# One root and reciprocal for all key norms, decays first, and six modulation chunks laid between them

**Profiler page.** One profiled execution on the slowest core, in us unless ns is written; L12 is line 12 of the kernel. 1 busy time (PEld: TensorE's weight loads), 2 busy tenths in 40 slices (PEclk: granted clock), 3 DMA queues, 4 the chain that ended last, 5 costly groups with the idle time before them and its releaser, 6 DMA issues.

```text
span 2624.4 us, 49132 instructions
## 1 busy us (share of the span) xinstructions
PE 2262.4 (86%) x20274; PEld 1704.3 (65%) x20274; DVE 1145.7 (44%) x1911; ACT 718.0 (27%) x1274; POOL 351.7 (13%) x389
## 2 busy tenths in 40 slices
PE   5999577888998878999679985888889978999996
PEld 4995367776887744555479753777668876555554
DVE  2357536554433612222264673555553345222224
ACT  3224334322212311222132233443222232221221
POOL 0000022210000132322100000221100002222320
PEclk8998789998999899999889895999989988999998
DMA  7325310000233298989543343000013253899896
GB/s 292 121 101 191 120 75 7 2 2 25 96 135 134 118 360 334 342 338 361 226 188 118 125 169 132 15 6 2 2 49 121 97 216 122 302 351 346 329 342 262
DMA packets 69267, 437.84 MB, mean 167 GB/s; under 512 B 23856, under 2 KB 26800, under 8 KB 37424
## 3 DMA queue, kind: packets, MB, share of 16 engines
q1 hardware_dynamic: 37504, 381.88, 37.7%
q0 software_dynamic: 28800, 37.83, 4.4%
q10 hardware_dynamic: 2736, 14.94, 1.4%
HBM read 545.96 MB, written 57.93 MB: 230 GB/s over the span
## 4 chain that ended last, share of the span: by engine, by line
PE 64%; DMA 14%; DVE 14%; issue 4%; ACT 3%; POOL 1%; SPq 0%; ACTq 0%; DVEq 0%; POOLq 0%
PE ps L1446 44%; DMA y_rows<-arena,mat 10%; PE ps L2023 8%; PE ps L2046 5%; DMA slot<-weights 2%; PE ps L2010 2%; DMA h_room<-weights 1%; DVE arena L1134 1%; DVE W_lo L440 1%; PE ps L2064 1%; DVE arena L1220 1%; DVE arena L1118 1%; PE ps L2033 1%; DVE arena L1039 1%; PE ps L1942 1%
## 5 line engine op out<-in xcount | busy, mean ns | idle before, releaser
L1446 PE MATMUL ps<-arena 64*64 64x64 f32 (+5 forms) x8704 | 465.2, 244 | 95.0 <-POOL arena L543 22.1
L1446 PEld LDWEIGHTS ps<-arena 64*64 64x64 f32 (+3 forms) x8704 | 397.2, 148 | 155.6 <-issue 47.6
L1446 PE MATMUL ps<-H_hi,W_lo 128*128 128x384 f32 x768 | 267.4, 348 | 30.7 <-DVE H_lo L934 25.2
L2023 PE MATMUL ps<-arena 128*64 128x256 f32 x1408 | 268.6, 390 | 20.8 <-ACT arena L846 17.0
L1446 PE MATMUL ps<-H_hi,W_hi 128*128 128x384 f32 x768 | 262.6, 342 | 0.0
L1446 PE MATMUL ps<-H_lo,W_hi 128*128 128x384 f32 x768 | 262.5, 342 | 0.0
L434 ACT ACTIVATE W_hi<-slot 128x3072 fp32r<-128x3072 f32 x44 | 121.9, 2770 | 381.1 <-DMA slot<-weights 171.8
L2023 PEld LDWEIGHTS ps<-arena 128*64 128x64 f32 x1408 | 155.6, 140 | 99.3 <-ACT arena L846 19.3
L543 POOL TENSOR_TENSOR arena<-arena,con 128x256 f32<-128x256 f32 x144 | 109.2, 758 | 814.9 <-ACT arena L750 563.7
L440 DVE TENSOR_TENSOR W_lo<-slot,W_hi 128x3072 fp32r<-128x3072 f32 x44 | 147.8, 3358 | 144.2 <-ACT W_hi L434 143.8
L2023 PE MATMUL ps<-h_room,arena 128*64 128x256 f32 x768 | 176.1, 382 | 0.0
(11 more groups left out here) (285 smaller groups left out, 3711.1 us busy)
## 6 DMA issues: line engine op xcount, KB each, us to landing
slot<-weights SPq DMA_DIRECT2D x130, 1536.0 KB, 6.8
arena<-weights SPq DMA_DIRECT2D x92, 1536.0 KB, 10.5
h_room<-weights ACTq DMA_DIRECT2D x48, 1536.0 KB
branches<-weights ACTq DMA_DIRECT2D x24, 1536.0 KB
arena<-y_rows SPq DMA_DIRECT2D x8, 1536.0 KB, 18.0
slot<-y_rows SPq DMA_DIRECT2D x4, 1536.0 KB, 8.2
mat<-params SPq DMA_DIRECT2D x3, 1664.0 KB, 12.0
h_room<-weights SPq DMA_DIRECT2D x2, 1536.0 KB, 27.1
```

The lines of the kernel that those rows point to most:

```text
L1446: mm = eng.matmul(*args, **kw)
L2023: mm = eng.matmul(ps[o, 2 + i % 2, 0:256], XT[:, i % 2, k, o], w[h][0][:, k * 256:(k + 1) * 256], start=(k == 0), stop=(k == KD - 1))
```

**Starting point.**

| | us |
|---|---|
| median of 3 runs | 2624.59 (2624.2 to 2632.05) |
| profiled execution, device time | 2626.4 |
| its span | 2624.4 |
| PE busy | 2262.4 (86%) |
| DVE busy | 1145.7 (44%) |
| ACT busy | 718.0 (27%) |
| POOL busy | 351.7 (13%) |
| mean granted TensorE clock | 0.925 |

**Computes.**

```python
mod = jnp.dot(jax.nn.silu(cvec), P['mod_w'][l]) + P['mod_b'][l]
...
o_attn = block_attention(q, k_all, v_all)
o_sgu = chunk_sgu(su, sv, P['sgu_norm_g'][l], P['sgu_ws'][l], P['sgu_bs'][l])
rkv = centred_conv(rkv, P['rwkv_conv'][l])
r, kr, vr = jnp.split(rkv, 3, axis=-1)
kk = heads(kr * P['rwkv_k_k'][l]).astype(jnp.float32)
kk = kk * lax.rsqrt(jnp.sum(kk * kk, axis=-1, keepdims=True) + 1e-12)
for d in range(2):
    w_d = jnp.exp(-DECAY_SCALE * jax.nn.sigmoid(w0 + jnp.dot(jnp.tanh(xw[:, :, d]), w2)))
    a_d = jax.nn.sigmoid(a0 + jnp.dot(xa[:, :, d], a2))
    k_d = heads(kr * (1 + (a_d - 1) * P['rwkv_k_a'][l]))
    s_fin, o_d = wkv_scan(s_init[d], r_h, heads(w_d), k_d, v_h, kk, heads(a_d), reverse=(d == 1))
```

**Modification.** All of it lies in the stage between softmax and scans, and in how a slot is given back.

- A slot is given back by the last product of `mod_chunk` itself, for all 16 chunks; `mod_rows` waits for the same count, and `mod_row_filled` is gone. `mod_turn` counts no slot.
- VectorE scales and squares the keys in its softmax loop at u = 24, into a new buffer KSQ.
- TensorE's order is: decays and rates of the first scan (banks 4 and 5); chunk 10; the gating; turn 10; chunk 11; the sums over heads; turn 11; chunk 12; two value blocks; turn 12; chunk 13; the third value block; the spreading; turn 13; chunk 14; turn 14; chunk 15; turn 15. All chunks use bank 2 and all turns bank 3.
- The sums over heads are four products of 32 columns, one per tile, into partitions 32j to 32j + 31 of bank 7: 16 partitions carry the sum of one head. ScalarE takes one root and VectorE one reciprocal of 385 columns (KR). TensorE spreads them back to 128 partitions with a new constant matrix `spread`, four products of 32 rows into banks 4, 5, 0 and 1, and VectorE multiplies each tile by its bank.
- ScalarE's order is: decays, row 10, rates, row 11, the root, row 12, exponentials, key rates, two value copies, row 13, the third value copy, rows 14 and 15.
- Some buffers move in SBUF. The first scan's `pair_grams` waits for `next_mod`'s copy, where the decays of the second scan did before.

The diff, cut to its core:

```diff
+CON, N_CON = offsets([("ident", P), ("heads", P), ("spread", P), ("ones", P), ...
...
                 def mod_rows(c, bank):
-                    eng.wait_ge(mod_row_filled, c + 1)
+                    eng.wait_ge(slot_taken[(C_MODB + c) % SLOTS], (C_MODB + c) // SLOTS + 1)
...
-                eng.wait_ge(kksq_ready, 1)
-                for j in range(QT):
-                    eng.wait_ge(kk_summed, j + 1)
-                    do(eng.activation(KQ[:, 4 + j, 0:CVW - 1], ps[:, 4 + j, 0:CVW - 1], ACT.Sqrt, bias=epscol[:, 1:2]), kk_root)
...
                 decays(0)
+                mod_rows(MOD_B, 2)
                 rates(0)
+                mod_rows(MOD_B + 1, 2)
+                eng.wait_ge(kk_summed, 1)
+                do(eng.activation(KR[:, 0:CVW - 1], ps[:, 7, 0:CVW - 1], ACT.Sqrt, bias=epscol[:, 1:2]), kk_root)
+                mod_rows(MOD_B + 2, 2)
                 exponentials(0)
                 key_rates(0)
-                for c in range(NT):
-                    eng.wait_ge(turned_filled, c + 2)
-                    do(eng.activation(VTM[:, c, :], ps[:, (0, 1, 4)[c], :], ACT.Copy), turned_ready)
-                for c in range(MOD_B, MOD_B + MOD_A):
-                    mod_rows(c, 6 + c % 2)
+                values_by_token(0)
+                values_by_token(1)
+                mod_rows(MOD_B + 3, 2)
+                values_by_token(2)
+                mod_rows(MOD_B + 4, 2)
+                mod_rows(MOD_B + 5, 2)
...
+                    if u == 24:
+                        for j in range(QT):
+                            do(eng.tensor_scalar(KK[:, j, 0:W1], K_[:, j, 0:W1], v_("k_k", j), None, ALU.mult))
+                        do(eng.tensor_tensor(KSQ[:, :, 0:W1], KK[:, :, 0:W1], KK[:, :, 0:W1], ALU.mult), kksq_ready)
...
-                eng.wait_ge(kk_root, 4)
-                do(eng.reciprocal(KQ[:, 4:8, 0:W1], KQ[:, 4:8, 0:W1]))
-                do(eng.tensor_tensor(KK[:, :, 0:W1], KK[:, :, 0:W1], KQ[:, 4:8, 0:W1], ALU.mult))
+                eng.wait_ge(kk_root, 1)
+                do(eng.reciprocal(KR[:, 0:W1], KR[:, 0:W1]), kk_root, 2)
+                for j in range(QT):
+                    eng.wait_ge(kk_summed, j + 2)
+                    do(eng.tensor_tensor(KK[:, j, 0:W1], KK[:, j, 0:W1], ps[:, (4, 5, 0, 1)[j], 0:W1], ALU.mult))
...
                     if k1 == KD:
-                        mm.then_inc(mod_row_filled, 1)
+                        mm.then_inc(slot_taken[(C_MODB + c) % SLOTS], 1)
...
-                        if m == 0:
-                            mm.then_inc(slot_taken[(C_MODB + c) % SLOTS], 1)
...
+                eng.wait_ge(p_exp, 24)
+                eng.wait_ge(cv_ready, 12)
+                decay_or_rate(0, 0)
+                decay_or_rate(0, 1)
+                eng.wait_ge(modb_ready, MOD_B)
+                mod_chunk(MOD_B, 2)
                 eng.wait_ge(sv_normed, NT)
                 eng.wait_ge(oattn_ready, 4)
...
-                eng.wait_ge(sgu_drained, 4)
+                eng.wait_ge(pt_ready, 24)
+                next_turn(0)
+                mod_chunk(MOD_B + 1, 2)
                 eng.wait_ge(kksq_ready, 1)
                 for j in range(QT):
-                    matmul(ps[:, 4 + j, 0:CVW - 1], heads, KQ[:, j, 0:CVW - 1], start=True, stop=True).then_inc(kk_summed, 1)
+                    mm = matmul(ps[per_head(j), 7, 0:CVW - 1], heads[:, 48:80], KSQ[:, j, 0:CVW - 1], start=True, stop=True)
+                mm.then_inc(kk_summed, 1)
+                next_turn(1)
+                mod_chunk(MOD_B + 2, 2)
+                eng.wait_ge(sgu_drained, 4)
+                values_by_token(0)
+                values_by_token(1)
+                next_turn(2)
+                mod_chunk(MOD_B + 3, 2)
+                eng.wait_ge(kk_root, 1)
+                values_by_token(2)
+                eng.wait_ge(rate_ready, 4)
+                eng.wait_ge(kk_root, 2)
+                for j in range(QT):
+                    if j >= 2:
+                        eng.wait_ge(turned_ready, j)
+                    matmul(ps[:, (4, 5, 0, 1)[j], 0:CVW - 1], c_("spread")[per_head(j), :], KR[per_head(j), 0:CVW - 1],
+                           start=True, stop=True).then_inc(kk_summed, 1)
+                for q in range(3, MOD_A):
+                    mm = next_turn(q)
+                    if q + 1 < MOD_A:
+                        mod_chunk(MOD_B + q + 1, 2)
+                mm.then_inc(modb_filled, 1)
...
-                        if n:
-                            eng.wait_ge(state_ready, n)
+                        eng.wait_ge(*((state_ready, n) if n else (modb_ready, MOD_B + 1)))
...
+    put("spread", m % 32 == 16 * (p // HD))
```

More of the change, by code:

```diff
@@ L265, in program @@
         H2 = h_room[:, KD * T:2 * KD * T].rearrange("p (k t) -> p k t", k=KD)
[L267 to L272, removed]
+        ROWS_IN = [at(o, D) for o in (12112, 1920, 2944)]
+        XT = at(4944, 2, KD, P)
+        YO = at(6992, 2, D)
+        H2T = at(4944, NT, D)
+        RO = at(9040, NT, D)
+        assert 12112 + D <= PARTS
         PROD = at(1984, NT * TOP_K, N_EXP)
@@ L1612, in _, with decay_or_rate, next_turn, values_by_token @@
                         mod_chunk(q, 2, (u % 3 - 1) * QT, u % 3 * QT)
+                def decay_or_rate(n, x):
+                    d, c = SCANS[n]
+                    src, name = ((XW, "w2"), (XA, "a2"))[x]
+                    b = ((4, 5), (5, 7))[n > 0][x]
+                    for j in range(QT):
+                        mm = matmul(ps[:, b, j * P:(j + 1) * P], m_(name)[half[d], j * P:(j + 1) * P],
+                                    src[half[d], c * P:(c + 1) * P], start=True, stop=True)
+                    mm.then_inc(wa_filled, 1)
+                def next_turn(q):
+                    return mod_turn(MOD_B + q, 3, 6 * q)
+                def values_by_token(c):
+                    for j in range(QT):
+                        mm = eng.transpose(ps[:, (0, 1, 7)[c], j * P:(j + 1) * P], CV[:, 8 + j, CV_AT[c]:CV_AT[c] + P], ident)
+                    mm.then_inc(turned_filled, 1)
+                eng.wait_ge(p_exp, 24)
[4 more added lines that the diff above has]
+                mod_chunk(MOD_B, 2)
                 eng.wait_ge(sv_normed, NT)
                 eng.wait_ge(oattn_ready, 4)
-                eng.wait_ge(cv_ready, 12)
                 for g in range(4):
@@ L1623, in _ @@
                     mm.then_inc(sgu_filled, 1)
-                eng.wait_ge(sgu_drained, 4)
+                eng.wait_ge(pt_ready, 24)
+                next_turn(0)
+                mod_chunk(MOD_B + 1, 2)
                 eng.wait_ge(kksq_ready, 1)
                 for j in range(QT):
-                    matmul(ps[:, 4 + j, 0:CVW - 1], heads, KQ[:, j, 0:CVW - 1], start=True, stop=True).then_inc(kk_summed, 1)
-                def decay_or_rate(n, x):
-                    d, c = SCANS[n]
-                    src, name = ((XW, "w2"), (XA, "a2"))[x]
-                    b = ((2, 3), (5, 7))[n > 0][x]
-                    for j in range(QT):
-                        mm = matmul(ps[:, b, j * P:(j + 1) * P], m_(name)[half[d], j * P:(j + 1) * P],
-                                    src[half[d], c * P:(c + 1) * P], start=True, stop=True)
-                    mm.then_inc(wa_filled, 1)
```

53 lines of the change are left out of this document (20 added, 33 removed).

**Forecast.** It took a ring of one slot fill at a time between softmax and scans, started late, as the bound. Savings of 41.5 and 42.7 us per layer, 84.2 in all, from 2624.6 gave 2541 us; range 2530 to 2558.

**Effect.** Faster: a run takes 3.2% less time than it did.

The kernel after took 2541.14 us (median of 4 runs, 2533.63 to 2557.26), the kernel before 2627.14 beside it. The ratio is 0.968, with a 95% interval from 0.9643 to 0.9717. Timed again later, in five rounds, it was 0.9656 (0.9625 to 0.9688). The profiled execution has a span of 2542.9 us, 81.5 less than before.

The account below looks back on a forecast made before the run.

Parts of the forecast that it names:

- The forecast case: Stage between softmax and scans shortened in both layers, to 2541 us (2534 to 2548); chance 0.45.
- the first rival: Short waits for chunks 13 to 15 bring TensorE's clock to half for the stage's rest: 2552 us; chance 0.30.
- The ring and its late start: Before the scans: one fill in flight, 9.8 us a chunk; first fill only at 302.91, behind ScalarE's first row copy.
- Squares at nothing: Squares moved into VectorE's softmax loop priced at nothing; up to 4.2 us per layer were that cover gone.
- my step for banks 0 and 1: Last two spreads wait for ScalarE's row 12, exponentials, key rates and value copies, to 292.6; spreads end at 293.3.
- Chunk 13 and the fills: TensorE waits for chunk 13's fill until 288.4; fills 14 and 15 land by 292.3 and at 296.7.
- The clock: the term that was wrong: Last chunks on TensorE priced at full clock, 1.4 us each.
- changes of shape: Gaps between TensorE products of different shape: 0 to 0.77 us for each of five, 0.2 taken.
- The 1 us either way that I allowed: At the scan's head, a further 1 us either way with the clock.
- VectorE as the bound: Second rival: VectorE and ScalarE become the bound, first update operand 3 to 5 us later, 2549 us; chance 0.12.
- Serial fills: Fourth rival: slot fills still go one after another, as if each waited for the row copies, 2569 us; chance 0.05.
- the fifth rival: TensorE enters the scans cold and their small products don't bring the clock up: slower, 2645 us; chance 0.02.

Follow-up runs that it names:

- e5_rows_early: Kernel after with the first two value copies and row 13 ahead of the key rates on ScalarE: 2543.99 us, ratio 0.9686.
- e9_both: Kernel after with ScalarE's row copies ahead of the key rates and unread filler products on TensorE ahead of chunks 13 and 15: 2534.74 us, ratio 0.9649.
- e11: Kernel after, unchanged, profiled a third time and timed again in five rounds: 2537.98 us (median of 6), ratio 0.9656.
- e10_wide_filler: Kernel after with wide norms, row copies ahead of the key rates, and fillers ahead of chunk 13, turn 13 and chunk 15: 2546.08 us, ratio 0.9682.

**Why the prediction was right.**

The forecast case happened, with part of the first rival in it. That the sum, 84.2 us, came as near as 0.6 to the 83.6 of the two stages is in part luck: by layer it was 41.5 and 42.7, and 40.1 and 43.5 were measured.

- **The ring and its late start**: right, and the release alone shows the ring's share, 21 to 22 us of a layer's 40 to 43. With it alone TensorE still waited 8.35 us for the first row copy, the late start.
- **Squares at nothing**: right where they were put. They took 3.55 us, and VectorE still waited 3.33 for TensorE afterwards. Behind the gating they cost 4 to 7.
- **Sizes**: norm sums 0.83 (0.9 taken), reciprocal 2.57 (2.45), each multiply from PSUM 0.57 to 0.59 (0.56 to 0.62), the first two spreads 0.92 for both (0.65 each); in the run with wide norms four products of the same length took 2.86 at full clock, by which two would be 1.43 (an estimate). The last spreads ended 21.0 us after the softmax's end (21.5), VectorE's update operand stood at 24.5 (25.2), chunk 14 began at 21.7 (22.4). The chain through ScalarE to the spreads is the one that my step for banks 0 and 1 had.
- **Chunk 13 and the fills**: it started 15.6 us in (16.6 forecast). Its fill came 6.3 us after the end of chunk 11 (283.15 to 289.41), as forecast, and chunk 11 ended 0.8 us earlier. Chunk 15, where it waited for its fill and nothing ahead of it was late (three stages of e5_rows_early and e9_both), began 24.3 to 24.7 us in (24.9 forecast).
- **The clock: the term that was wrong.** I took 1.4 for chunk 14, which ran at about half rate in five stages of six, and chunk 15 did in four. From the start of chunk 14 to the first scan product it was 9.4 us in layer 0 and 7.1 in layer 1, and 5.9 at full clock with the fillers: so the clock cost 3.6 and 1.3 us. My sum had 7.3 there, 1.1 of it for changes of shape that cost nothing, and chunk 14 began 0.7 us earlier than I had it. The first scan product came 31.1 and 28.8 us after the softmax's end; 29.7 was forecast. So the sum of the layers was right, though two of its terms were off in opposite ways.
- **The head of the scan**: 3.0 us longer than before in layer 0 (11.4 against 8.4), 2.7 shorter in layer 1 (8.4 against 11.1). The 1 us either way that I allowed holds only because the layers cancel; in e11 both heads took 11.4.
- **Changes of shape**: TensorE ran from 273.86 to the wait for chunk 13 through six changes of shape with one gap, of 0.31, that has VectorE as its releaser. The Trainium skill's drain at each change of tiling mode (TensorEngine Tiling (Array Packing), Key Properties) is not seen on the matmul side here.
- **The rivals**: VectorE as the bound did not happen, and not even the wide norms brought it about. Serial fills did not happen. The first rival happened in part, at half clock from chunk 14 on. The scans were entered at half clock in four stages of six, as the fifth rival has it, but that cost 3 us and not 100: over 161.9 us from `next_mod`'s copy in layer 0 the granted clock was 0.90 (0.96 before), and the rest of the layer took no longer.

**What to carry to other kernels.**

A buffer should be given back by the last instruction that reads it, not by one that comes after another engine's answer; but how much that brings depends on what else makes the next reader wait. Where a short stage mixes waits of 1 to 2 us with light products, read the granted clock product by product: here it cost 1.3 to 3.6 us in the stage and 3 more in the scan behind it, where a further reordering saved 1.4, and five products that nobody reads took it away. In the kernel's time, whose runs scatter by some 0.5% either way, that gain was not seen. An engine's long instruction may be made four times shorter and bring little, if a row copy on another engine is due at the same time.

**What the runs showed of the hardware that I had not expected.**

Idle pieces of 1.7 to 2.0 and 0.7 to 0.95 us around products of 32 rows came ahead of a chunk 14 at about half rate in five stages of six. With the second piece gone (row copies ahead of the key rates) and the first, of 2.0 us, still there, chunk 14 took 1.50 us in both layers. With both pieces filled the granted clock was 1.00 over the whole stage, in both layers. A scan entered at half clock had its first level product 2.5 to 3.1 us later than one entered at full clock.

Fills that overlapped with another cost little: 6.0 to 6.4 us for fill 13, 6.6 to 7.3 for fill 15 with early row copies, 8.1 for fill 14 in e10_wide_filler and up to 8.5 for fill 15 with the release alone, where a lone one took 6.2. And the kernel after, unchanged, ended its softmax anywhere between 271.5 and 273.9 us in three profiles; over all thirteen, whose code ahead of the stage is nearly the same, it was 271.1 to 276.7. So differences of some us in one span say nothing of an edit elsewhere; the length of a stage in the profile does, with the head of what follows it.
